# GpSimd, not VectorE, scales the output rows of 30 of 32 blocks, in two passes

## The chip, the cores and the metric

One Trainium2 chip, all 8 cores. Each core runs the same program on one of the 8 batch entries, and no core needs another's data. The metric is device time in microseconds (us) of the slowest core.

## What is computed

x is (8, 4096, 1024) float32; a core holds one batch entry, 4096 rows of 1024. One layer, then a last RMSNorm:

```python
h = rmsnorm(x, norm_g[l])
proj = jnp.einsum('bsd,de->bse', h, w_in[l])
q, k, v, z_a, u_b, v_b, z_b, g_a, g_b = jnp.split(proj, pts, axis=-1)
y_a = stick_breaking_attention(q, k, v) * jax.nn.silu(z_a)          # 8 heads x 64, causal
y_b = spatial_gating(gelu(u_b), gelu(v_b), ...) * jax.nn.silu(z_b)  # 8 groups x 64
merged = sigmoid(g_a) * (y_a @ w_up_a[l]) + sigmoid(g_b) * (y_b @ w_up_b[l])
x = x + jnp.einsum('bsd,de->bse', merged, w_out[l])
return rmsnorm(x, final_norm_g)   # x * rsqrt(mean(x*x) + eps) * g, in float32
```

The change is in the last line: each row of x is multiplied by a number of its own, rsqrt(mean of squares + eps), and by the vector final_norm_g.

## The kernel before, in words

A core works on 4096 rows as 32 blocks of 128 rows (`NB`) and 8 tiles of 512 rows (`NT`). Three streams of work are interleaved on every engine.

- Fills, phase A (first quarter of the span): RMSNorm of x, transposes, and the projections to q, k, v and z_a.
- Fills, phase B: for each tile t, the steps v, u, z, ga/gb, s, pa/pb and o. "o" is the output projection: 8 fills per tile, two (halves `hf` of 512 columns) for each of the tile's four blocks.
- Attention: units "z" (scores to PSUM), products in a ring of 28 slots in SBUF (`dve_pr`, 128x1024 f16), scalings of four slots at once (`dve_x`, 128x4096 f16), and output matmuls.

The order on each engine is a written-out table: `PE_ORDER`, `ACT_ORDER`, `DVE_ORDER` and `SP_ORDER` are run-length strings, one letter for the next step of a stream (PE: f fill, a attention, o attention outputs; VectorE: e emptying of a PSUM bank, r rest, p product, x scaling, y end of a chain). `follow` takes one step of the named stream for each letter. They come from a planner ahead of time. Engines run their own list strictly in order and meet at semaphores. GpSimd has no table: `pool_main` is one plain sequence. SyncE (SP) issues all loads and most stores in one in-order queue.

The end of a block `blk` of the output, before the change:

1. VectorE, L1290: adds the PSUM bank of each half to `xr[blk % 3]`, a 128x1024 float32 buffer that holds the residual x. There are three such buffers.
2. ScalarE, L1030 (`act_os`): sum of squares of the row into `c_os`.
3. VectorE, L1373 (`dve_os`): mean plus eps, into `c_or`.
4. GpSimd, L1485: `c_or` to the power -0.5 (128x1).
5. VectorE, L1381 (`dve_fin`): `xr = xr * c_or * fg`, one pass of 128x1024 float32.
6. GpSimd, L1486: waits for step 5. L1487: issues the DMA of the block to `out`.
7. SP, L610 to L611 (`sp_xr`): the load of x for block blk + 3 into the same buffer waits until the store of block blk has landed. For the fourth block of a tile this load stands in SP's list at the fill "o" 3 of the same tile; the first three blocks of a tile are loaded at "z" 3.

GpSimd has for each tile two more small steps ahead of the four blocks (L1481, the variances of the spatial gating, 128x16). The second half of block NB-1 ends the kernel. In VectorE's list, step 5 of block b stands after the second half of the add of block b+1, and for the last block of a tile after the third "v" of the next tile.

Of the kernel before, what the change touches and what calls it, by code (L numbers as in the profile page):

```python
# [32 lines left out]


PE_ORDER = unpacked(
    "43f2a2f2a21f2a7f2a9f2a3f2a2f2a4f2a14f2a4f2a4f2a5f2a8f2a2faoa4f2a4fo2a3f2a3fo2a4fo2a4f2a4f2a5f2a8f2a"
    "2faoa3f2a4fo2a3f2o2a3f2a3f2a3f2a2f2a6f3ao2aoa2o4f2a4f2a3f2afa3fafafa5f2a2f2a5f3o2a3f2a3f2a3f2a4f2a6f"
    "afa4faoa2faofa3f2aof2a2f2a3f2a7f2a3f2a4f2o2a3f2a3fo2a3f2a3f2a3f2a5f2a2f2a4f2o2a3fo2a3f2a3f2a2f2a2f2a"
    "3f2a6f2a3f2afo2f2ao2fo2a3fo2a3f2a2f2a2f2a5f2a5f2a2f2a2of2a3f2o2a3f2af6a3f2a4f2a2f2a4f2o2a3f2o2a3f2a"
    "3f2a2f2a2f2a6f2a2f2afo2fo2a3f2o2a3f2a2f2a4f2a3f2a5fo2a3f2o2a2f2a6f2a6f2a2fao3f2a3fo4a3f2a3f4a2o2a2fo"  # L40
    "2a2f2a3fafafa2f2a5f2o2a3f2a3f2a3f2a6f2a2f2ao3fo2a3fo2a2f2a2f2a3f3af2o2a2f2a2f2a3f2a6f2a2f2a4f2o2aof"
    "2a3f2a4f2a9faf2ao3fo2a3f2a2fafa2f2af2a4f2a2f2a4f2o2a3fo2a3f2a2f2a2f2a4f3a2f3o2a3f2a3f2a3f2a3f2a4f4ao"
    "2fo2afo2a3f2a4f2a2f2a5fa2f2afaofa3f2o2a3f2a4f2a5f2a4f2a2f2a2of2a3fo2a2f2a2f3a3fa3fa2f2a5f2o2a3fo2a3f"
    "2a3f2a3f2a4f4ao2fo2a3fo2a3f2a2f2a2f2a4faf2a3fo2a4f2o2a3f2a4f2a2f4a2f2a3f2a4f2o2a3fo2a3f2a5f2a2fafaf"
    "2a6f3ao2ao2aoao4a3f2a2fa3f2a2f2afo2fo2a3fo2a3f2a3f2a3f2a2f2a3f3af2o2a3f2o2a3f2a3f2a3f2a2f2a4f2a3f2a"
    "5fo2a3f2o2a2f2a6f2a3f2a8f2a3f2a2fao3fo2afo2aoafaf2a2f3a3fa2fafa2f2a5f2o2a3fo2a3f2a3f2a2f2a2f2a3f2a5f"
    "af2a3f2o2a3f2o2a3f2a2f3afa2f2a3f2a6f2a2f2a2foaoa3fo2a3fo2a3f2a6f2a4f2a3f2a2f2a2fao3fo2afo2ao7afa3f2a"
    "4f2a2f2afo2fo2a3fo2a3fo2a3f2a2f2a2f2a3f2a5faf2a3f2o2a3fo2afo2a3f2a2f2a3f2a3f2a6fafa2f2a2o2a2f2a3f2o"
    "2a4f2a3f2a5f2a3f2a4fa2f2ao2f2a2fo2aoao8afa5fa2fa2f2aoao2a3fa2o5f2a6fa4f4o32f")
ACT_ORDER = unpacked(  # L50
    "2re2re2rer4er5er2er3aea5er2e2ar4e2aere4are2ae2a4ere2aere2a2eae2ae3ar4aearae4aereae3a2er2a2e2a2eaeara"
    "e3ar4ae2ae4aer2a2e2ae2ae2ar10a3e3r3aeae3aer9aereaeae2ae3ara2re2a2e4aeaerarae9aerae3a2e2ar2e2ae2a2e4a"
    "e4ae4ae6a2e4ae2ae2ae2ae4ae4aeaea2e2ar2ear2e3a3r2are2ra2eae3re4ae2a2e2r2ae2aer2ae2rae13aeae3a2e4a2e4a"
    "e6aere4a2e8ar3ar2ar3a2era2era3era2e2r2aea2e2ra2eae2r2ar2a2er2arare5a3er4ae2ae7aeae2ae2ae2ae6aere2ae"
    "2ae4ae4ae8ar4ar2ar2a2e2arara3eareaererea2e2r2e2araere2re2ae3a2r3e2arae2ae7aear4a2e4ae4ae2ae2ae3arae"
    "2ae6ae7ar3ar3ar2a2ear2a3e2re2a2e2r2a4ra2eae2rer4ae2a2e2r2ae2a3er3arae6aeae3a2e4aear7a2e4a2e4ae2ae7ar"
    "ar3ar3a2e6ar2e2ara2rae2a5r3e2a2e2rer2area2e3a3erae3ae2r18a2e4a2e4aear3ae4ae4a2e4a2e8ar3ar2ar3a2era2e"
    "ara2rae3ra2e2r3eare2r3aea2e2rae4a3ear2ae3ar7aeae3a2e4a2e5arar4a2e2ae2ae8ar6ar2ara2e2ara2e2ae2r2e2a2e"
    "2ra2e2rea2e3r4ar2er3aea2erer2ae2ae16a2e4aear3a2e4ae2ae4a2e2ar4ar6ar2ar5ara2e4ar2ae2ra2era2r2e2a3e2ra"
    "2eae3r2area2e2aea2e2r2ar2are19a3e2aea3e2ae2a4e4r")  # L60
DVE_ORDER = unpacked(
    "6re3re5r4e2re2r5erer3e2re2pep4e2reprer2epep2e6repe2pe2repe2p2ererpererpep2epep2ep2erxeryx2erxerexy3p"
    "2rpy2pey2rp2e2p3eperpr2ep2erxerxexexey2pepry3pe2pep2rep3xyx2ery2rereprpe3peperp3er2pep2e2xrx2py2pe2p"
    "2e3rprerpepep2ex2erxrerx3epry2pe3pe3p2rp2exrx2erexpe2pe2pype2p2epepe2p2exex2ex4py2pepepepe2pepepep3e"
    "xexe2xpr3pryr3pe3r2pe3r2pe7rpe9rprp3r2xer2x2rp2ey3rp3rp2rp2rp2rpr3p3e2rerprpepeprp2x2e2xpr2py2p2epr"
    "2peper2pep2er2x2e2xr2py2p2eperpeprpepererexexexr2p2r2p2erprp3rp7rprxe3rxe3rprprpy3rp4rerprp3rp3rp3rp"
    "3r2xexrp2rp2rpr2p4e3rprpepexrx2eprpy4p2er2p3eprxexexr3pepepr3p2er2xe2pypeprpepeperprep2erx2r2x2erpr"
    "4p3rp7rpre6rp4rxerx4r2eyrprp3rp2rpre2rp2rp2rp2rp2rprp4e3rprx2exrexpepepr3peper3p2er3x2py2pepeperpepe"
    "pr2p2er3x2epr3pepeprepre2pe2rep2rx2e2xrp3ryp4rpre2rep8rprer2p3rp4rprprp2r2xerx2rp3re2rp2re2rp2rprp4e"
    "3r2prpe2per2x2expr3pyp2eprpep2epr2pe3xepr4p2epr3p2er2epre2xexeper2pyrerpeprprpr2pr3p2eprxe2rxex4rp3r"  # L70
    "2pre6reprprp3rp4rpe2rp3rp2rpe5rerp2xr2x2rp2ryr2p4e3rprpe2peprpxpx2expr4pepepr3pep2epr3p2er4x4pyp2epr"
    "pep2erpeprpe2pererexexexr2p2r2p2e2r3perpe9rpre4re2rprp8rp4rxer3x2rp3rey2rp2rp2rp2rper2p4e3rprpepeprx"
    "px2expr5p2epr2peper2p2ep2eprpe2xe2xprepypep2e2r2pe4peprepre2peperx2rx2e2x2rprp2r2p4rp3rpre6reper2prp"
    "3rp4rerp4rp2rp2rxer3x2rp2ry2rp2rpr2pepr3e2rpr2p2epr2pxpx2e2xperpepepr6peper3pepepre2x2e2xpr3epyrp2ep"
    "r2pe2pe2per2perpreprepxrx2r2e2xe2p3r2prp3rp3rprep3rpe3rprp4rp4rpe2rp7rx2erxe2x2rpy2rp2rp2rpr2pep3e4r"
    "4pxp3x11p4xy2er3er2er2er2er2er2erer3e2r2ere3r2e2r")
# [1150 lines left out]

# [345 lines left out]
```

## Time and profile before

| | us |
|---|---|
| median of 3 runs | 1573.98 |
| all three | 1573.98, 1564.16, 1682.6 |
| the profiled execution's own time | 1565.72 |
| its span (slowest core, core 3) | 1563.7 |
| spans of the 8 cores | 1549.3 to 1563.7 |
| PE / DVE / ACT / POOL busy in the span | 87% / 77% / 73% / 11% |

PE is TensorE, DVE VectorE, ACT ScalarE, POOL GpSimd, SP SyncE. "Span" is from the first to the last instruction. An instruction shown as "L1381" is at that line of the kernel before. On DVE the next instruction can start while the last 0.1 us or so of the one before is still shown as busy, so starts of neighbours are nearer than durations say.

In the rows further down, a row by windows gives the window, its length, busy us of each engine (x instructions), the granted clock of TensorE, the DMA share and GB/s; a row of a timeline gives start, us, engine, line, operation, out<-in, shapes, and in brackets the engine's idle time before and what ended it; a row of a group gives busy us, mean ns, and idle time before it by releaser; a row of waits gives us in total, times, longest.

### The profile page before, as it was taken

The page shows a single profiled execution, that of the slowest core. Times are in us where ns is not written, and L with a number is a line of the kernel's source. Part 1 is how long each engine was busy: PE and PEld are TensorE (multiplying, and loading weights), DVE is VectorE, ACT ScalarE, POOL GpSimd, SP SyncE. Part 2 cuts the span into 40 slices and gives each one's busy share as a digit, 9 for nine tenths or more (in the row PEclk, how much of TensorE's full clock was granted, in tenths as well). Part 3 has the DMA queues.
Part 4 walks back from the last instruction along what each step waited for, and adds up shares of the span by engine and source line. Part 5 has one row for each costly group of instructions (what it writes and reads, how often), then busy time and mean ns, then how long its engine had stood idle before and what let it go on. Part 6 is the DMA issues. An engine that isn't in the chain of part 4 may idle for free.

```text
span 1563.7 us, 26955 instructions; the slowest of 8 cores (1549.3 to 1563.7 us)
## 1 busy us (share of the span) xinstructions
PE 1363.5 (87%) x7543; PEld 562.8 (36%) x7543; DVE 1197.8 (77%) x1677; ACT 1142.3 (73%) x1420; POOL 167.9 (11%) x164
## 2 busy tenths in 40 slices
...
GB/s 221 118 187 175 164 170 96 139 144 141 145 112 138 115 198 160 88 122 219 117 107 159 187 116 108 209 129 109 145 178 136 125 184 154 93 152 180 149 141 95
DMA packets 121647, 227.79 MB, mean 146 GB/s; under 512 B 49568, under 2 KB 85920, under 8 KB 114336
## 3 DMA queue, kind: packets, MB, share of 16 engines
...
## 4 chain that ended last, share of the span: by engine, by line
PE 51%; DMA 14%; DVE 11%; ACT 11%; issue 11%; SPq 1%; DVEq 1%; POOL 0%; ACTq 0%; POOLq 0%
PE ps L746 12%; PE lp L812 7%; PE ps L846 6%; PE ps L769 5%; PE ps L699 5%; DVE ring L1400 5%; PE ps L779 4%; DMA U<-x 4%; ACT ring L1042 4%; PE ps L739 3%; DMA dv_s<-U 3%; PE lp L828 2%; DMA y_s<-za 2%; DMA U<-w_in 2%; ACT L L1052 2%
## 5 line engine op out<-in xcount | busy, mean ns | idle before, releaser
L1042 ACT ACTIVATE ring<-lp 128x1024 f16<-128x1024 f32 x576 | 565.3, 1028 | 174.9 <-PE lp L812 137.4
L1392 DVE TENSOR_TENSOR ring<-ring 128x1024 f16<-128x1024 f16 x500 | 342.6, 687 | 87.1 <-ACT ring L1042 75.0
L1400 DVE TENSOR_TENSOR ring<-ring,X 128x4096 f16<-128x4096 f16 x144 | 325.3, 2286 | 46.0 <-ACT X L1058 45.9
L746 PE MATMUL ps<-U 128*128 128x512 bf16 x1024 | 248.1, 386 | 12.0 <-DVE U L1132 5.4
L812 PE MATMUL lp<-q,kT 64*128 64x512 bf16 x1152 | 213.6, 415 | 30.7 <-ACT ring L1042 23.4
L699 PE MATMUL ps<-U 128*128 128x512 bf16 x768 | 185.0, 392 | 11.2 <-DMA U<-w_in 3.7
L846 PE MATMUL ps<-ring,dvb 128*64 128x512 f16 x1152 | 152.2, 394 | 31.8 <-DVE ring L1400 30.5
L746 PEld LDWEIGHTS ps<-U 128*128 128x128 bf16 x1024 | 94.5, 99 | 147.2 <-issue 49.3
L769 PE MATMUL ps<-U 128*128 128x512 bf16 x512 | 127.0, 388 | 13.8 <-DVE U L1315 7.3
L812 PEld LDWEIGHTS lp<-q,kT 64*128 64x128 bf16 x1152 | 67.7, 138 | 169.1 <-issue 166.5
L779 PE MATMUL ps<-U 128*128 128x512 bf16 x512 | 121.0, 385 | 6.7 <-DMA U<-w_s 5.9
L739 PE MATMUL ps<-U 128*128 128x512 bf16 x512 | 118.7, 383 | 2.6 <-ACT U L913 2.5
L1485 POOL TENSOR_TENSOR st<-st,nh 128x1 f32<-128x1 f32 x32 | 27.2, 849 | 808.3 <-DVE st L1373 808.1
L699 PEld LDWEIGHTS ps<-U 128*128 128x128 bf16 x768 | 72.2, 100 | 106.2 <-issue 34.4
L846 PEld LDWEIGHTS ps<-ring,dvb 128*64 128x64 f16 x1152 | 59.3, 111 | 115.5 <-issue 83.9
L1285 DVE TENSOR_TENSOR U<-ps,U 128x512 f16<-128x512 f32 x116 | 77.5, 686 | 26.3 <-PE ps L769 25.4
L1058 ACT ACTIVATE X<-lp 128x1024 f16<-128x1024 f32 x76 | 75.7, 1017 | 25.4 <-PE lp L828 25.3
L828 PE MATMUL lp<-L,cstb 128*128 128x512 f16 x272 | 74.2, 396 | 21.7 <-ACT L L1052 21.3
L1052 ACT ACTIVATE L<-ring,tiny 128x1024 f16<-128x1024 f16 x76 | 84.4, 1142 | 1.8 <-DVE ring L1392 1.3
L769 PEld LDWEIGHTS ps<-U 128*128 128x128 bf16 x512 | 46.6, 99 | 81.8 <-issue 34.8
L779 PEld LDWEIGHTS ps<-U 128*128 128x128 bf16 x512 | 47.9, 99 | 72.8 <-issue 21.4
L1481 POOL TENSOR_TENSOR st<-st,nh 128x16 f32<-128x16 f32 x16 | 53.1, 3317 | 187.0 <-DVE st L1342 187.0
...
## 6 DMA issues: line engine op xcount, KB each, us to landing
...
```

The costliest lines, as they stand in the source:

```text
L699: ins = e.matmul(ps, lhsT=W1[:, c, col:col + 128], rhs=hT1[t % 2][:, c, :], start=(c == 0), stop=(c == 7))
L739: ins = e.matmul(ps, lhsT=w[:, c, m * 128:(m + 1) * 128], rhs=hT3[:, c, :], start=(c == 0), stop=(c == 7))
L746: ins = e.matmul(ps, lhsT=w[:, o + c * 128:o + (c + 1) * 128], rhs=hT3[:, c, :], start=(c == 0), stop=(c == 7))
L769: ins = e.matmul(ps, lhsT=w[:, o + c * 128:o + (c + 1) * 128], rhs=(ya3 if kind == "pa" else gs3)[:, c, :], start=(c == 0), stop=(c == 3))
L779: ins = e.matmul(ps, lhsT=mT3[:, c, b * 128:(b + 1) * 128], rhs=w[:, c, :], start=(c == 0), stop=(c == 7))
L812: ins = e.matmul(ps[:, hh * 512:(hh + 1) * 512], lhsT=kT[HP[hh], p, base + i:base + 128 * G:G], rhs=qb[ch % 4][HP[hh], :], start=True, sto ...
L828: ins = e.matmul(ps[:, hh * 512:(hh + 1) * 512], lhsT=nLater if j == s else nOnes, rhs=Lb[j % 3][:, hh * 512:(hh + 1) * 512], start=(j == ...
L846: ins = e.matmul(OB[HP[hh], :], lhsT=dvb[b % 2][:, r0 + i, hh * 64:(hh + 1) * 64], rhs=ring[:, slot(k), hh * 512:(hh + 1) * 512], start=fi ...
L1042: e.activation(out=ring[:, slot(k), :], in_=ZP[TICK["z", k] % 2], func=AF.Sigmoid, scale=-0.125).then_inc(a_sig, 1)
L1052: e.activation(out=Lb[s % 3], in_=ring[:, slot(kl), :], func=AF.Ln, bias=tiny).then_inc(a_ln, 1)
L1392: e.tensor_tensor(out=ring[:, slot(k), :], in0=ring[:, slot(k - 1), :], in1=ring[:, slot(k), :], op=ALU.mult).then_inc(v_pr, 1)
L1400: e.tensor_tensor(out=ring[:, k:k + 4, :], in0=ring[:, k:k + 4, :], in1=Xb[s % 4].unsqueeze(1).to_broadcast([128, 4, 1024]), op=ALU.mult). ...
```

## The change

For blocks 0 to 29, `dve_fin` is no longer called. GpSimd does its work in two instructions: the first multiplies `xr` by the per-row number (`tensor_scalar`, one tensor input), the second multiplies the product by `fg` (`tensor_tensor`, two tensor inputs), both 128x1024 float32 in SBUF and in place. Each waits for the one before it, and the store waits for the second. Blocks 30 and 31 (NB-2 and NB-1) stay as they were, with GpSimd waiting for VectorE. The four order tables are made anew, and differ from early in phase A on; the counts of letters are the same, but for 30 fewer "r" in VectorE's. The tables are cut here to their names and first lines.

```diff
 PE_ORDER = unpacked(
-    "43f2a2f2a21f2a7f2a9f2a3f2a2f2a4f2a14f2a4f2a4f2a5f2a8f2a2faoa4f2a4fo2a3f2a3fo2a4fo2a4f2a4f2a5f2a8f2a"
+    "43f2a2f3a3fa22f2a5f2a10f2a2f2a4f2a10f2a4f2a4f2a4f2a8fafa4faoa2f2a2fo2f2a2fo2a3fo2a3f2a2f2a4f2a4f2a5f"
 ACT_ORDER = unpacked(
 DVE_ORDER = unpacked(
 SP_ORDER = unpacked(
...
@@ -234,7 +234,7 @@
         sem("d_wv"), sem("a_sq"), sem("a_g"), sem("v_z"), sem("v_za"), sem("a_cp"), sem("v_in"), sem("a_sg"), sem("v_g"), sem("a_sz"), sem("v_gs"), sem("a_lsq"), sem("v_ln"),
         sem("g_vr"))
     a_za, a_sx = sem("a_za"), sem("a_sx")
-    v_yb, v_m, v_os, a_os, g_or, v_fin = sem("v_yb"), sem("v_m"), sem("v_os"), sem("a_os"), sem("g_or"), sem("v_fin")
+    v_yb, v_m, v_os, a_os, g_or, v_fin, g_fin = sem("v_yb"), sem("v_m"), sem("v_os"), sem("a_os"), sem("g_or"), sem("v_fin"), sem("g_fin")
 
 
     def c_ss(blk):
@@ -1175,8 +1175,6 @@
                     yield from ln_s1(e, t, m - 2)
                 if m == 1 and t > 0:
                     yield from dve_os(e, 4 * t - 1)
-                if m == 2 and t > 0:
-                    yield from dve_fin(e, 4 * t - 1)
             elif kind == "u":
                 yield from dve_in(e, t, 4 + m, x)
                 if m == 0:
@@ -1220,8 +1218,8 @@
                 b, hf = m // 2, m % 2
                 if hf == 0 and b > 0:
                     yield from dve_os(e, 4 * t + b - 1)
-                if hf == 1 and b > 0:
-                    yield from dve_fin(e, 4 * t + b - 1)
+                if hf == 1 and 4 * t + b - 1 == NB - 2:
+                    yield from dve_fin(e, NB - 2)
         yield from dve_os(e, NB - 1)
         yield from dve_fin(e, NB - 1)
 
@@ -1376,8 +1374,6 @@
 
     def dve_fin(e, blk):
         e.wait_ge(g_or, blk + 1)
-        if blk == 0:
-            e.wait_ge(d_fg, 16)
         e.scalar_tensor_tensor(out=xr[blk % 3], in0=xr[blk % 3], scalar=c_or(blk), in1=fg, op0=ALU.mult,
                                op1=ALU.mult).then_inc(v_fin, 1)
         yield 1
@@ -1483,7 +1479,17 @@
                 blk = 4 * t + b
                 e.wait_ge(v_os, blk + 1)
                 e.tensor_tensor(out=c_or(blk), in0=c_or(blk), in1=nh[:, 0:1], op=ALU.pow).then_inc(g_or, 1)
-                e.wait_ge(v_fin, blk + 1)
+                if blk < NB - 2:
+                    if blk == 0:
+                        e.wait_ge(d_fg, 16)
+                    e.wait_ge(g_or, blk + 1)
+                    e.tensor_scalar(out=xr[blk % 3], in0=xr[blk % 3], scalar1=c_or(blk), scalar2=None,
+                                    op0=ALU.mult).then_inc(g_fin, 1)
+                    e.wait_ge(g_fin, 2 * blk + 1)
+                    e.tensor_tensor(out=xr[blk % 3], in0=xr[blk % 3], in1=fg, op=ALU.mult).then_inc(g_fin, 1)
+                    e.wait_ge(g_fin, 2 * blk + 2)
+                else:
+                    e.wait_ge(v_fin, blk - NB + 3)
                 e.dma_start(out=out_d[blk * 128:(blk + 1) * 128, :], in_=xr[blk % 3]).then_inc(d_out[blk % 3], 16)
 
     def pool_rs(e, blk):
```

## Rows read from the trace of the kernel before

**Rows 1.** The page: busy time, and the chain that ended last by engine.
```profile
PE 1363.5 (87%) x7543; PEld 562.8 (36%) x7543; DVE 1197.8 (77%) x1677; ACT 1142.3 (73%) x1420; POOL 167.9 (11%) x164
PE 51%; DMA 14%; DVE 11%; ACT 11%; issue 11%; SPq 1%; DVEq 1%; POOL 0%; ACTq 0%; POOLq 0%
```

**Rows 2.** Busy by window: seven stretches with output blocks; last row, between them.
```profile
560.00:600.00 40.00, 36.77 (x196) 15.47 (x196) 29.78 (x39) 32.72 (x45) 4.99 (x8) 1.00 0.59 208
...
sum 280.00, PE 266.61 PEld 110.24 DVE 235.44 ACT 239.56 POOL 41.28; mean PE 38.09 PEld 15.75 DVE 33.63 ACT 34.22 POOL 5.90
...
sum 699.00, PE 609.93 PEld 243.45 DVE 590.06 ACT 523.59 POOL 46.49; mean PE 87.13 PEld 34.78 DVE 84.29 ACT 74.80 POOL 6.64
```

**Rows 3.** Groups on DVE and POOL, by form.
```profile
L1381 DVE SCALAR_TENSOR_TENSOR U<-U,st,fgs 128x1024 f32<-128x1024 f32 x32 | 40.9, 1279 | 6.3 <-POOL st L1485 6.3
...
L1485 POOL TENSOR_TENSOR st<-st,nh 128x1 f32<-128x1 f32 x32 | 27.2, 849 | 808.3 <-DVE st L1373 808.1
```

**Rows 4.** Timeline, DVE and POOL: around 60, 850 and 1016 us.
```profile
60.34 2.34 POOL L1474 TENSOR_TENSOR wsb<-ring 128x1024 bf16<-128x1024 f32 x1 [11.53 <-DMA ring<-msk]
65.36 0.15 DVE L1153 TENSOR_SCALAR st<-st 128x1 f32<-128x1 f32 x1 [7.54 <-ACT U L937]
...
850.63 0.56 POOL L1485 TENSOR_TENSOR st<-st,nh 128x1 f32<-128x1 f32 x1 [86.87 <-DVE st L1373]
...
1015.69 2.28 DVE L1400 TENSOR_TENSOR ring<-ring,X 128x4096 f16<-128x4096 f16 x1
1015.93 2.46 POOL L1485 TENSOR_TENSOR st<-st,nh 128x1 f32<-128x1 f32 x1 [14.34 <-DVE st L1373]
...
1022.22 1.28 DVE L1381 SCALAR_TENSOR_TENSOR U<-U,st,fgs 128x1024 f32<-128x1024 f32 x1
1023.41 0.69 DVE L1392 TENSOR_TENSOR ring<-ring 128x1024 f16<-128x1024 f16 x1
```

**Rows 5.** DVE in the 28 windows of 3.5 us behind each L1485: all, L1381, ring.
```profile
sum 98.00, DVE 92.43; mean DVE 3.30
...
sum 98.00, DVE 31.86; mean DVE 1.14
...
sum 98.00, DVE 35.12; mean DVE 1.25
```

**Rows 6.** The same windows: L1295 and L1301.
```profile
sum 98.00, DVE 8.25; mean DVE 0.29
...
sum 98.00, DVE 3.21; mean DVE 0.11
```

**Rows 7.** SP's and DVE's waits, by line.
```profile
SPq L610 <- DMA out<-U: 103.5, 8, 18.6
...
DVE U L1381 <- POOL st L1485: 6.3, 8, 1.5
```

**Rows 8.** Timeline: load for the fourth block (L611) and its adds (L1290), tiles 3 and 6.
```profile
998.45 0.33 SPq L611 DMA_DIRECT2D U<-x  x1
1005.63 1.28 DVE L1290 TENSOR_TENSOR U<-ps,U 128x512 f32<-128x512 f32 x2
...
1416.36 0.33 SPq L611 DMA_DIRECT2D U<-x  x1
1426.14 1.28 DVE L1290 TENSOR_TENSOR U<-ps,U 128x512 f32<-128x512 f32 x2
```

**Rows 9.** The chain that ended last: a piece of tile 3, and from 1545 us.
```profile
998.45 6.68 DMA U<-x
...
1545.15 1.30 DVE U L1381
1546.99 2.97 DMA out<-U
1550.03 3.42 DMA U<-x
1553.71 1.29 DVE U L1290 x2
```

More of the change, by code:

```diff
@@ L35 @@
 PE_ORDER = unpacked(
-    "43f2a2f2a21f2a7f2a9f2a3f2a2f2a4f2a14f2a4f2a4f2a5f2a8f2a2faoa4f2a4fo2a3f2a3fo2a4fo2a4f2a4f2a5f2a8f2a"
[L37 to L49, printed above, removed]
-ACT_ORDER = unpacked(
[L51 to L60, printed above, removed]
@@ L61 @@
-DVE_ORDER = unpacked(
[L62 to L76, printed above, removed]
@@ new lines @@
+    "43f2a2f3a3fa22f2a5f2a10f2a2f2a4f2a10f2a4f2a4f2a4f2a8fafa4faoa2f2a2fo2f2a2fo2a3fo2a3f2a2f2a4f2a4f2a5f"
+    "3ao2aoa2o10f2a2f2a4fafa3f2a2f2a3f2a7f2a3fa2fa2f2o2afo2a3fo2f2a5f2a3f2a2f2a7f2a2f2a5f3o2a3f2a3f2a3f2a"
+    "4fafa6f2a4f2afo4f2aof2a3fo2a2f2a3f2a7f2a2f2a4f2o2a3f2a3fo2a3f2a3f2a3f2a5f2a2f2a4f2o2a3fo2a3f2a3f2a2f"
+    "2a2f2a3f2a6f2a3f2afo2f2ao2fo2a3fo2a3f2a2f2a2f2a5f2a9f2a2f2a4f2o2ao2ao8a3f2a3f2a2f2a5f2o2a3f2o2a3f2a"
+    "3f2a2f2a2f2a6f2a2f2afo2fo2a3f2o2a3f2a2f2a4f2a3f2a5f2o2a3fo2a2f2a6f2a6f2a2fao3f2a3fo4a3f2a3f4a2o2a2fo"
@@ new lines @@
+    "2a2f2a3fafafa2f2a5f2o2a3f2a3f2a3f2a6f2a2f2ao3fo2a3fo2a2f2a2f2a3f3a2f2o2a3f2a3f2a3f2a6fafa2f2a2o2ao2a"
+    "4f2a3f2a10faf2ao2fo2a3f2a5f2a2f4a5f2a2f2a5f2o2a3fo2a3f2a2f2a2f2a5fa2f2a3f2o2a3fo2a3f2a3f2a3f2a3fafa"
+    "3fo2a4f2o2a3f2a3f2af2a6f2a7fa2f2afoa2fa2fo2ao4a4f2a6f4a2o2ao3a2fafa2f3a4fa2f2a3f2o2a3fo2a3f2a3f2a3f"
+    "2a4f4aof2o2a3f2a3f2a2f2a2f2a4faf2a3fo2a4f2o2a3f2a4f2a2f4af2a2f2a5f2o2a3fo2a6f2a3f2a2fafafafa5f3aoaoa"
+    "o2ao3a3f2a2f3a5f2af2a3fo2a3f2o2a3f2a3f2a2f2a2f2a3f3a2f3o2a3fo2a3f2a3f2a3f2a2f2a4f2a3f2a5f2o2a3fo2af"
@@ new lines @@
+    "2a2f2a2f2a3f2a9fa2f2ao3fo2afo2aoafaf2a2fafa2f2af2a3f2ao2f4ao2aof2a2f2a2f2a3f2a4f3a3f2o2a3f2o2a3f2a3f"
+    "2a3f2a3f2a3f2a4f4ao2fo2afo2ao2a3f2a4f2a4f2a4f2a2f2afa6f3o2afo2a2fa2fa6f2a3f2a3f2a2fafa3f3afao3f2aof"
+    "3ao2ao2a2fa2f2a3f2a5faf2a3f2o2a3f2o2a3f2a3f2a3f2a3f2a3f2a6f4ao2ao2ao2a4fo7f2a4f2a2f4a2fa4f2a4f3o2aoa"
+    "2fa6f2a2f2a2fafafafa4f2af2a3f2ao6fo2a4f2o2a3f2a6fa6f4o32f")
+ACT_ORDER = unpacked(
+    "2re2re2rer4er5er2er3ae2aea4er3ere2a2e2aere2are2ae2a3e2aere2aere2a2eae3aer5araeae5aer2ae2ae2a2er2a2e"
+    "9ara3e2ae2aer2ae6aereae3a2e6aer2ae2re3aerae2ae2ar6aeaere3a2e3ar2a2rea2e4aer2aeaer9aereae3ae2ar2e2ae"
+    "2a2e4ae4ae4ae6a2e4ae2ae2ae2ae4ae4aeaea2e2ar2ear2e3a3r2are2ra2eae3rear2e3a2e2are3reae19aeae3a2e4a2e4a"
+    "e6aere4a2e8ar3arar4a2ear2era3era2e2r2aea2e2ra2eae2r2ar2a2er2arare5a3er4ae2ae7aeae2ae2ae2ae6aere2ae2a"
+    "e4ae4ae6ar2ar5ara2e4a2r2a3eaera2e2r2e2rea2e2araere2re2ae2a2r2e2aere2ae9aear2ae2ae2ae2ae4a2e2ar2ae2ae"
+    "2ae7ar3ar2ar4a2ear2era3erae2r2aera3ra3ea3r6aer2e2area2e5a2e2r14a2e2ae2ae2ae2ar2ae6ae4a2e4ae2ae7arar"
+    "3ar3a2e6ar2ar2e2ae2r2a4r2erea2eae3r2area2e2area2e4aerer18a2e2ae2ae2ae2ar4ae4ae2ae2ae2ae2ae8ar3arar4a"
+    "2e2a2r2e3a2r2are4r3e2aera2e3re5a2e3area2eaer2ae6ar10ae2ae6a2e2ae2ae3arar2ae2ae2ae6ae9ar2ar2ar4a2e2ar"
+    "2ere3a2erar2era3e2ra2ea3r2a2r2e2area2eaer6a2e12ae2ae4aer2ae2ae2ae2ae2ae2ae3ar5ar8a2rar3a2e5a2rarera"
+    "2e2a2e2ra3e2ra2eae3r2area2e2area2e2a2rare7a2eaeae2a2e2ae2a5e4r")
```

22 lines of the change are left out of this document (19 added, 3 removed).

## The prediction

> **What bounds the kernel now.** I read the page first: TensorE is busy for 87% of the span, VectorE 77%, ScalarE 73%, GpSimd 11%, and the chain that ended last lies on TensorE for 51% and on VectorE for 11% [rows 1]. The reader is to see that VectorE is a second engine with modest weight, and that GpSimd has room. A share of the whole span says little about the place of the change, so I then read busy time by window. Output blocks are finished in seven stretches of 40 us (tiles 0 to 6, from 560, 708, 845, 985, 1130, 1265 and 1405 us) and at the end. In these TensorE is busy for 266.6 of 280 us, 95%, and VectorE for 235.4, 84%; between them it is 87% and 84% [rows 2]. So where the change acts TensorE is nearly full, and VectorE has 45 of 280 us left. Third, the groups, for prices [rows 3]; fourth, the timeline, for what VectorE and GpSimd do to each other [rows 4]; last, where the stores of the blocks lie on a chain [rows 8, 9].
>
> **What is removed.** Thirty passes of VectorE, each shown as 1.28 us, but the next instruction starts 23.41 - 22.22 = 1.19 us later [rows 3, 4]. That is 35.7 us of VectorE work, of which 28 x 1.19 = 33.3 us lie in the seven stretches. With it goes VectorE's waiting for the power step, 6.3 us in all [rows 7]. A block is also no longer scaled when VectorE's list comes to it, but as soon as GpSimd has its power.
>
> **What is added on GpSimd.** For 30 blocks, a pass with one tensor input and one with two. The second has a near row: 128x1024 float32 times float32 took 2.34 us, inside 7.5 us in which VectorE was idle [rows 4]. The first has none. It lies between a 128x1 step (0.56 us undisturbed) and those 2.34 [rows 4]; it moves the same elements with one input fewer, so I take the middle, 1.45 us, and keep both ends. Both passes: 3.8 us (2.9 to 4.7), 30 x 3.8 = 114 us on an engine that is busy for 168 of 1564 us [rows 1]. The new waits (each pass for the one before, the store for the second) hold up GpSimd alone. Queued behind them are the next block's power and the next tile's two variance steps, for which VectorE's normalising waits; GpSimd sat idle for 808 us ahead of 24 power steps [rows 3], so I cost that at nothing before the end. If that cover were gone it would be up to 3.8 us a tile.
> The Trainium skill (GPSIMD Engine Reference, "Engine selection") calls one-input work "roughly line-rate". My estimate from its 1.2 GHz is 1024 / 1.2 = 0.85 us, which would make the pair 3.2 us. No row here shows it.
>
> **What the new passes do to VectorE.** This is the disputed term. The rows show one direction: the power step takes 0.56 us undisturbed, and 2.46 us when it starts 0.24 us after a 2.28 us scaling with two SBUF inputs (L1400); it ended 0.42 us after the scaling did [rows 4]. So a GpSimd read of SBUF waited out a VectorE instruction with two SBUF inputs. No row shows the other direction, as GpSimd's one long pass ran while VectorE was idle. The bounds are zero (VectorE never waits) and the full time of both passes. I take the symmetric case, nearest to the 2.46: a VectorE instruction with two SBUF inputs waits until the GpSimd pass is done. How often is one at hand? In the 28 windows of 3.5 us behind the power steps, where the passes will lie, VectorE was busy for 92.43 of 98 us, 31.86 of it the passes that go. Of the other 60.6 us, 35.12 (ring) + 8.25 + 3.21 = 46.6 us, or 77%, are instructions with two SBUF inputs [rows 5, 6]. So a block costs VectorE 0.77 x 3.8 = 2.9 us and gives back 1.19: net +1.7 us, 28 x 1.7 = 48 us more VectorE time in the seven stretches. In the last tile its work beside the passes is the adds with one input in PSUM, which I leave at nothing.
> The Trainium skill (SBUF — State Buffer, "Who interferes with whom") states that rule: the port pair that the two share is "an exclusive lock", held for the whole instruction, against VectorE instructions with two SBUF inputs when GpSimd reads SBUF. The trace agrees for GpSimd as the loser (2.46 us for 0.56). It speaks against this change: by it the passes cost VectorE more than they save.
>
> **From VectorE time to kernel time.** VectorE can be 94% busy (92.4 of 98 us [rows 5]), which is 264.1 of 280 us. It had 235.4 [rows 2] and gets 48: 19.3 us don't fit. Between the stretches both engines have 13 to 16% left [rows 2], and the ring lets attention run behind by up to 28 units, so part is made up; the bounds are none and all of it. I take half: +9.7 us.
>
> **The fourth block's load.** In each tile the store of block 4t frees the buffer into which block 4t+3 is loaded, and SP waits for it with everything behind it in its queue (103.5 us in 8 waits [rows 7]). The adds of that block start 7.2 and 9.8 us after the load's issue in tiles 3 and 6 [rows 8], and in tile 3 the load itself, 6.68 us, is on the chain [rows 9]. Taking 6.7 us for every load, the seven have 2.1, 1.8, 1.6, 0.5, 1.2, 2.5 and 3.1 us to spare (tiles 3 and 6 are [rows 8]). The store now comes after 3.8 us of passes in place of 1.3, so 2.5 us later (1.6 to 3.4, and more where a pass waits for VectorE): 0.4 + 0.7 + 0.9 + 2.0 + 1.3 = 5.3 us of VectorE held up at the head of its list. Half of it again: +2.7 us (0 to 12).
>
> **The end.** Here that chain is bare: the pass of block 28 (1545.15, 1.30), its store (issued 1546.99, landed after 2.97), the load of block 31 (3.42), the last adds at 1553.71 [rows 9]. +2.5 us (1.6 to 3.4). Behind it on GpSimd stand block 29's power and passes, then block 30's power, at about 1554.5, for which VectorE waits ahead of its last adds; the load lands at about 1556, so this second chain is just covered.
>
> **The tables.** A new order moves attention earlier or later by some units. No row prices it. It can gain as well as lose; I put 8 us either way on it, half a per cent, as a guess for the range alone.
>
> **The sum.** Against the profiled execution's own time: 1565.7 + 9.7 + 2.7 + 2.5 = 1580.6, say 1581 us. That execution is near the lowest of the three runs (1564.16) and 8 us under the median, 1573.98; I compare with the 1565.7. About 2% is what a measurement of this kernel can tell from no change: faster is under 1534, slower over 1597.
>
> **Rivals.**
> A, VectorE becomes the bound (slower). All of its losses pass through, as TensorE is 95% busy in the stretches and can't catch up: 1565.7 + 48 + 5.3 + 2.5 = 1622. With passes of 4.7 us a block costs 0.77 x 4.7 - 1.19 = 2.4 us, 28 x 2.4 = 67, and 1641. For it: VectorE is 84% busy there already. Against it: its share of the chain is 11%. It decides from 54% passed through, (1597 - 1565.7 - 2.5) / 53.3.
> B, relief. VectorE doesn't wait for GpSimd's reads, or hardly. It gives back 33.3 + 6.3 = 39.6 us; half of it on the path, 1565.7 - 19.8 + 2.7 + 2.5 = 1551. For it: no row shows VectorE delayed. Against it: the wait in the other direction is plain. With all of the 39.6 through, 1531.
> C, nothing moves but the end: losses and savings on VectorE both vanish in slack, 1568.
>
> **Chances.** Forecast (waits both ways, partly made up, 1572 to 1597): 0.48. A: 0.20. B within 2%: 0.16, B over 2%: 0.04. C: 0.12. So faster 0.04, within 2% 0.76, slower 0.20. The range runs from B's 1551 less part of the tables' 8 us to the lower half of A's cases: 1546 to 1612.
>
> **What the new profile would show.** Two new POOL groups of 30, at about 1.45 and 2.34 us, longer where they start behind a scaling. If the symmetric case holds, some products and scalings are stretched or follow gaps of 1 to 3 us that no semaphore explains, all beside POOL's passes; VectorE's busy time and gaps in the seven stretches rise by about 48 us. If B holds, VectorE's busy time falls by about 38 us (30 x 1.28) and durations stay. The fourth block's adds come later after the first block's power. I am wrong if both passes together take much over 4.7 us, if the new tables move more than the passes do, or if TensorE absorbs 7 us more of VectorE a tile.

## The result

Slower. The ratio to the kernel before is 1.0216, 95% interval 1.0166 to 1.0266; forecast was 1581 / 1565.7 = 1.010, range 0.987 to 1.030. Three of the changed kernel's five runs had a die at a lower clock and are left out; the other two took 1611.67 us (profiled) and 1600.63 us. The same kernel on another chip gave 1.030 (1.0234 to 1.0365). The interval reaches under 2%, so whether the loss passes 2% is not settled by the first comparison; that the kernel is slower is.

The page of the changed kernel, busy time and chain, against [rows 1]:

```profile
PE 1380.0 (86%) x7543; PEld 568.3 (35%) x7543; DVE 1210.3 (75%) x1647; ACT 1145.1 (71%) x1420; POOL 340.9 (21%) x224
PE 54%; DMA 11%; ACT 11%; DVE 10%; issue 9%; POOL 3%; SPq 1%; DVEq 0%; ACTq 0%; POOLq 0%
```

TensorE is busy for 16.5 us more with the same 7543 matmuls. VectorE, rid of 30 passes of 1.28 us (38.4 us), is busy for 12.5 us more: 50.9 us came back elsewhere (46.0 if counted from e4 below, which has the new tables and next to no passes: 1210.3 - 1164.3). GpSimd has 173 us more.

The groups that changed, against [rows 3] (busy us, mean ns, idle before and what ended it):

```profile
L1388 DVE TENSOR_TENSOR ring<-ring 128x1024 f16<-128x1024 f16 x500 | 370.7, 743 | 120.4 <-ACT ring L1042 109.2 <-DVE ring L1388 0.9
L1396 DVE TENSOR_TENSOR ring<-ring,X 128x4096 f16<-128x4096 f16 x144 | 332.8, 2338 | 57.1 <-ACT X L1058 57.1
...
L1486 POOL TENSOR_SCALAR U<-U,st 128x1024 f32<-128x1024 f32 x30 | 99.8, 3328 | 5.2 <-POOL st L1481 5.2
L1489 POOL TENSOR_TENSOR U<-U,fgs 128x1024 f32<-128x1024 f32 x30 | 74.3, 2478 | 4.5
```

Of the same four the view of tiles, with the least, median and longest in ns and the stretch of time; the first two lines are the products and scalings of the kernel before:

```profile
L1392 DVE TENSOR_TENSOR ring<-ring x500: 677/686/709, 76.5 to 1506.8; 128x1024 f16<-128x1024 f16 x167
L1400 DVE TENSOR_TENSOR ring<-ring,X x144: 2279/2284/2294, 168.2 to 1519.2; 128x4096 f16<-128x4096 f16 x144
...
L1388 DVE TENSOR_TENSOR ring<-ring x500: 673/686/2864, 78.5 to 1545.6; 128x1024 f16<-128x1024 f16 x167
L1396 DVE TENSOR_TENSOR ring<-ring,X x144: 2276/2284/4439, 166.5 to 1558.0; 128x4096 f16<-128x4096 f16 x144
...
L1486 POOL TENSOR_SCALAR U<-U,st x30: 2846/2867/6439, 560.5 to 1591.5; 128x1024 f32<-128x1024 f32 x30
L1489 POOL TENSOR_TENSOR U<-U,fgs x30: 2339/2354/3208, 563.5 to 1594.5; 128x1024 f32<-128x1024 f32 x30
```

The medians of VectorE's products (L1388) and scalings (L1396) are what they were; single ones are four times, or twice, as long. The one-input pass (L1486) takes 2.85 us at least, more than the two-input one (L1489, 2.34).

What one pass does to VectorE, in the timeline (start us, duration us, engine, line; in brackets the idle time before). Around 581 us a one-input pass, around 1469 us a two-input pass:

```profile
580.52 2.85 POOL L1486 TENSOR_SCALAR U<-U,st 128x1024 f32<-128x1024 f32 x1 [0.17 <-POOL st L1481]
580.66 1.51 DVE L1293 SCALAR_TENSOR_TENSOR U<-U 128x512 f16<-128x512 f16 x1 [0.75 <-ACT U L913]
582.09 0.41 DVE L1299 TENSOR_TENSOR U<-U 128x512 f16<-128x512 f16 x1
...
1468.76 2.34 POOL L1489 TENSOR_TENSOR U<-U,fgs 128x1024 f32<-128x1024 f32 x1
1468.78 2.86 DVE L1388 TENSOR_TENSOR ring<-ring 128x1024 f16<-128x1024 f16 x1 [0.22 <-ACT ring L1042]
```

The product of 0.686 us, started 0.02 us behind the two-input pass, took 2.86: it was held for 2.18 of the pass's 2.34 us. The instruction of 0.684 us beside the one-input pass took 1.51 and ended at 582.17, so it ran from about 581.48: it was held until 0.97 us into a pass of 2.85, and the next two-input instruction (582.09) ran at its usual 0.41 us while the pass still went on. A one-input pass holds VectorE at its start only; e9 below has nothing but such passes.

What that does to TensorE. The timeline around 724 us:

```profile
719.79 4.37 DVE L1396 TENSOR_TENSOR ring<-ring,X 128x4096 f16<-128x4096 f16 x1
...
724.31 1.16 PE L846 MATMUL ps<-ring,dvb 128*64 128x512 f16 x8 [3.09 <-DVE ring L1396]
```

The windows there, with columns as in [rows 2] (the granted clock is the third number from the end):

```profile
716.00:722.00 6.00, 5.23 (x29) 2.10 (x27) 4.75 (x4) 5.59 (x8) 5.68 (x3) 1.00 0.44 117
722.00:724.00 2.00, 0.00 (x0) 0.00 (x0) 2.00 (x1) 1.99 (x3) 1.42 (x3) 1.00 1.03 406
724.00:728.00 4.00, 3.05 (x18) 1.13 (x20) 4.00 (x5) 1.82 (x3) 3.83 (x2) 0.64 1.00 365
728.00:732.00 4.00, 4.00 (x21) 1.32 (x18) 3.69 (x5) 3.65 (x6) 3.85 (x2) 0.51 0.88 296
732.00:736.00 4.00, 4.00 (x27) 1.81 (x26) 2.81 (x5) 2.09 (x5) 1.34 (x3) 1.00 0.37 146
```

A scaling held for 2.09 us keeps TensorE waiting for 3.09 us; behind that pause its granted clock is 0.64 over 4 us and then 0.51 over 4 us, which is about the lower of its two levels, 1.2 GHz of 2.4, before it is back at 1.00. Here the wait is paid a second time in slower matmuls.

The end, against [rows 9], and the first power step of tile 0, against [rows 4]:

```profile
559.72 0.56 POOL L1481 TENSOR_TENSOR st<-st,nh 128x1 f32<-128x1 f32 x1 [87.87 <-DVE st L1371]
...
1583.43 0.55 POOL L1481 TENSOR_TENSOR st<-st,nh 128x1 f32<-128x1 f32 x1 [71.91 <-DVE st L1371]
1584.15 2.85 POOL L1486 TENSOR_SCALAR U<-U,st 128x1024 f32<-128x1024 f32 x1 [0.17 <-POOL st L1481]
1587.15 2.35 POOL L1489 TENSOR_TENSOR U<-U,fgs 128x1024 f32<-128x1024 f32 x1
...
1598.05 0.58 POOL L1481 TENSOR_TENSOR st<-st,nh 128x1 f32<-128x1 f32 x1
1598.74 1.28 DVE L1377 SCALAR_TENSOR_TENSOR U<-U,st,fgs 128x1024 f32<-128x1024 f32 x1 [8.78 <-POOL st L1481]
1599.94 1.28 DVE L1288 TENSOR_TENSOR U<-ps,U 128x512 f32<-128x512 f32 x2
```

From the last tile's first power step to the end of the span it was 1563.7 - 1544.5 = 19.2 us before and is 1610.0 - 1583.4 = 26.6 us: +7.4. VectorE sits for 8.78 us ahead of block 30's pass, for a power step queued behind the passes of block 29, and its last adds stand behind it. From tile 0's first power step to tile 7's it was 978.8 us before (565.68 to 1544.49, same groups of the trace), and is 1023.7.

### The profile page after: what moved, and what is told of

Read it like the earlier page. It is cut to its first block, busy times and chain, and to the rows that moved or that the text cites. A ratio compares the mean times of both kernels' runs of the same rounds, so it can differ in the third digit from the quotient of the medians.

```text
span 1610.0 us, 27015 instructions; the slowest of 8 cores (1570.4 to 1610.0 us)
## 1 busy us (share of the span) xinstructions
PE 1380.0 (86%) x7543; PEld 568.3 (35%) x7543; DVE 1210.3 (75%) x1647; ACT 1145.1 (71%) x1420; POOL 340.9 (21%) x224
## 4 chain that ended last, share of the span: by engine, by line
PE 54%; DMA 11%; ACT 11%; DVE 10%; issue 9%; POOL 3%; SPq 1%; DVEq 0%; ACTq 0%; POOLq 0%
PE ps L746 12%; PE ps L699 7%; PE lp L812 7%; PE ps L846 6%; PE ps L769 6%; DVE ring L1396 5%; ACT ring L1042 4%; PE ps L739 3%; DMA dv_s<-U 3%; PE ps L733 3%; PE ps L779 3%; PE lp L828 3%; DMA U<-w_in 2%; DMA U<-x 2%; PE ps L702 2%
## 5 line engine op out<-in xcount | busy, mean ns | idle before, releaser
L1388 DVE TENSOR_TENSOR ring<-ring 128x1024 f16<-128x1024 f16 x500 | 370.7, 743 | 120.4 <-ACT ring L1042 109.2
L1396 DVE TENSOR_TENSOR ring<-ring,X 128x4096 f16<-128x4096 f16 x144 | 332.8, 2338 | 57.1 <-ACT X L1058 57.1
L1481 POOL TENSOR_TENSOR st<-st,nh 128x1 f32<-128x1 f32 x32 | 27.8, 870 | 739.6 <-DVE st L1371 739.2
L846 PE MATMUL ps<-ring,dvb 128*64 128x512 f16 x1152 | 157.4, 406 | 30.5 <-DVE ring L1396 29.4
L746 PEld LDWEIGHTS ps<-U 128*128 128x128 bf16 x1024 | 94.2, 99 | 149.1 <-issue 53.9
L699 PEld LDWEIGHTS ps<-U 128*128 128x128 bf16 x768 | 72.0, 99 | 109.2 <-issue 35.9
L1486 POOL TENSOR_SCALAR U<-U,st 128x1024 f32<-128x1024 f32 x30 | 99.8, 3328 | 5.2 <-POOL st L1481 5.2
L1058 ACT ACTIVATE X<-lp 128x1024 f16<-128x1024 f32 x76 | 76.0, 1019 | 26.6 <-PE lp L828 26.5
L1497 POOL TENSOR_TENSOR st<-st,nh 128x1 f32<-128x1 f32 x32 | 26.6, 830 | 276.7 <-DVE st L1153 276.7
```

The source lines that it names most:

```text
L699: ins = e.matmul(ps, lhsT=W1[:, c, col:col + 128], rhs=hT1[t % 2][:, c, :], start=(c == 0), stop=(c == 7))
L746: ins = e.matmul(ps, lhsT=w[:, o + c * 128:o + (c + 1) * 128], rhs=hT3[:, c, :], start=(c == 0), stop=(c == 7))
L846: ins = e.matmul(OB[HP[hh], :], lhsT=dvb[b % 2][:, r0 + i, hh * 64:(hh + 1) * 64], rhs=ring[:, slot(k), hh * 512:(hh + 1) * 512], start=fi ...
L1388: e.tensor_tensor(out=ring[:, slot(k), :], in0=ring[:, slot(k - 1), :], in1=ring[:, slot(k), :], op=ALU.mult).then_inc(v_pr, 1)
L1396: e.tensor_tensor(out=ring[:, k:k + 4, :], in0=ring[:, k:k + 4, :], in1=Xb[s % 4].unsqueeze(1).to_broadcast([128, 4, 1024]), op=ALU.mult). ...
L1486: e.tensor_scalar(out=xr[blk % 3], in0=xr[blk % 3], scalar1=c_or(blk), scalar2=None, op0=ALU.mult).then_inc(g_fin, 1)
```

## The experiments

Theory P says that the passes make the loss, theory T that the new tables do. All ratios are to the kernel before, run on the same chip. "Seven tiles" is the time from tile 0's first power step to tile 7's in the profile of the slowest core, "VectorE" its busy time on the page; without its 30 passes and with nothing held it is 1165.6 us (e3). The edits are given in short, with `...` for what is left out. Of these kernels e3, e4, e6, e7 and e9 leave rows wrongly scaled or unscaled, as their texts say, and serve for their time alone.

| kernel | tables | ratio, 95% interval | VectorE us | seven tiles us |
|---|---|---|---|---|
| before | old | 1 | 1197.8 | 978.8 |
| changed | new | 1.0216, 1.0166 to 1.0266 | 1210.3 | 1023.7 |
| e1, VectorE scales | new | 1.0107, 1.0050 to 1.0164 | 1199.2 | 999.4 |
| e2, GpSimd scales | old | 1.0181, 1.0140 to 1.0222 | 1215.4 | 1006.3 |
| e3, 16 columns | old | 0.9969, 0.9939 to 0.9999 | 1165.6 | 978.0 |
| e4, 16 columns | new | 1.0030, 0.9985 to 1.0076 | 1164.3 | 991.9 |
| e6, late, no hold | old | 1.0022, 0.9980 to 1.0063 | 1165.5 | 983.1 |
| e7, hold, early store | old | 1.0156, 1.0096 to 1.0215 | 1208.4 | 1002.9 |
| e8, both two-input | old | 1.0340, 1.0267 to 1.0414 | 1239.8 | 1026.7 |
| e9, both one-input | old | 1.0078, 1.0040 to 1.0115 | 1182.8 | 987.0 |
| e12, four pieces | old | 1.0181, 1.0142 to 1.0221 | 1193.1 | 1003.1 |

**e1.** The new tables with VectorE's pass; its 30 steps are put back into VectorE's table.

```diff
+                if hf == 1 and b > 0: yield from dve_fin(e, 4 * t + b - 1)   # all blocks, and at "v" 2
-                    e.tensor_scalar(...)  -  e.tensor_tensor(...)            # GpSimd's passes
+                e.wait_ge(v_fin, blk + 1)
```

> The new tables with the old work: VectorE scales all 32 blocks in one pass, its 30 steps put back into the new VectorE table at their old distance behind the step before. If the passes of GpSimd are the cause of the 2.2% (theory P), the ratio to the kernel before is 0.995 to 1.005. If the new order is (theory T), it is 1.015 to 1.025 with no pass on GpSimd, and the first power step of tile 3 and later comes 8 to 45 us later than before.

1.0107: between the two theories. The new order costs about 1% with no pass on GpSimd at all. Power steps of tiles 4 and 5 (first blocks) in this kernel:

```profile
1146.05 0.56 POOL L1487 TENSOR_TENSOR st<-st,nh 128x1 f32<-128x1 f32 x1 [97.10 <-DVE st L1375]
1303.91 0.56 POOL L1487 TENSOR_TENSOR st<-st,nh 128x1 f32<-128x1 f32 x1 [99.22 <-DVE st L1375]
```

157.9 us apart, where the kernel before has 1271.06 - 1136.00 = 135.1; the last interval between first power steps (1444.23 to 1569.79) is 9.3 us shorter than before. So the new tables put more time into the middle tiles and less into that before the last. Which of the moved steps costs it was not tried.

**e2.** The old tables with the new work; 30 steps are taken out of VectorE's table and nothing else.

> The old tables with the new work: GpSimd's two passes for blocks 0 to 29, the 30 steps taken out of the old VectorE table and nothing else moved. Theory P: 1.015 to 1.03 (VectorE delayed by the passes, some 50 us of stretched instructions, and about 7 us more at the end). Theory T: 0.995 to 1.005, but for the 7 us at the end.

1.0181, as theory P has it. **e3** and **e4** take both passes down to 16 columns:

```diff
-  out=xr[blk % 3], in0=xr[blk % 3], ...            in1=fg
+  out=xr[blk % 3][:, 0:16], in0=xr[blk % 3][:, 0:16], ...  in1=fg[:, 0:16]
```

> As the one before, with both passes on 16 columns of 1024, so that rows are left unscaled in columns 16 to 1023 for blocks 0 to 29. VectorE is relieved and GpSimd holds nothing for long. Theory P: 0.98 to 0.995, below the kernel before by the relief alone (36 us of VectorE time, a third to a half of it on the path), and 35 to 50 us under the kernel with the full passes. Theory T: the same as the kernel with the full passes within 0.5%.

> The changed kernel (new tables) with both passes on 16 columns of 1024; rows are left unscaled in columns 16 to 1023 for blocks 0 to 29. Theory P: 0.98 to 0.995. Theory T: 1.01 to 1.02, as the new order stays.

Full against short passes: 1.0181 - 0.9969 = 2.1% with the old tables, 1.0216 - 1.0030 = 1.9% with the new, about 33 and 29 us. So the passes are most of the loss. The whole relief of VectorE is worth 0.3% (0.0 to 0.6 by its interval), less than P expected, and e3 came out just above P's range. e4 missed the ranges of both theories: the new order costs 0.6% here. VectorE's products and scalings in the groups of e2:

```profile
L1394 DVE TENSOR_TENSOR ring<-ring 128x1024 f16<-128x1024 f16 x500 | 366.4, 735 | 90.3 <-ACT ring L1044 78.8 <-DVE ring L1394 0.9
L1402 DVE TENSOR_TENSOR ring<-ring,X 128x4096 f16<-128x4096 f16 x144 | 340.1, 2388 | 48.5 <-ACT X L1060 48.5
```

And in the groups of e3:

```profile
L1394 DVE TENSOR_TENSOR ring<-ring 128x1024 f16<-128x1024 f16 x500 | 343.5, 689 | 96.3 <-ACT ring L1044 84.5 <-DVE ring L1394 1.5
L1402 DVE TENSOR_TENSOR ring<-ring,X 128x4096 f16<-128x4096 f16 x144 | 325.5, 2287 | 47.2 <-ACT X L1060 47.0
```

With the short passes the means are back at 689 and 2287 ns.

**e5.** Old tables, GpSimd's passes for blocks 0 to 27 only.

```diff
-                if blk < NB - 2:   # GpSimd scales
+                if blk < NB - 4:
```

> Old tables; GpSimd's passes for blocks 0 to 27 only, VectorE scales all four blocks of the last tile. The stretch from the first power step of the last tile to the end was 19.2 us before and 26.6 us in the changed kernel. If those 7 us are GpSimd's queue at the end, this is 6 to 8 us under the old tables with all 30 blocks (1.0181): ratio 1.013 to 1.015. If the end is set by something else, it stays at 1.018.

It has no ratio of its own. Its two lowest runs, 1593.66 and 1591.48 us, are about 7 us under the three lowest of e2, 1596.87, 1599.95 and 1602.54, on another chip. The profile shows the end plainly: from the last tile's first power step to the end it is 1592.1 - 1572.8 = 19.3 us, as before the change, where e2 has 1595.2 - 1568.6 = 26.6.

**e6 and e7** take the two sides of the passes apart: lateness of the store, and reading of SBUF. Theory H says that holding VectorE makes the loss, its rival that lateness does.

```diff
 e6, in place of the two passes:
+  e.tensor_tensor(out=pz[:, 0:14], in0=pt[:, 0:14], in1=nh[:, 0:14], op=ALU.pow)
+  e.tensor_tensor(out=pz[:, 0:12], in0=pt[:, 0:12], in1=nh[:, 0:12], op=ALU.pow)
 e7, behind dma_start of the block:
+  e.tensor_scalar(out=fg, in0=fg, scalar1=one, scalar2=None, op0=ALU.mult)
+  e.tensor_tensor(out=fg, in0=fg, in1=one.to_broadcast([128, 1024]), op=ALU.mult)
```

> Old tables; in place of the two passes GpSimd runs two powers of 128x14 and 128x12 on scratch (about 2.9 and 2.5 us, reading some 60 bytes a partition), so stores and GpSimd's queue are as late as with the passes, but SBUF is hardly read. The rows of blocks 0 to 29 are left unscaled. Theory H (VectorE waits while GpSimd reads SBUF): 1.000 to 1.006, the 7 us at the end and little more, and VectorE's products back at 687 ns in the mean. Theory L (late stores, late loads of the fourth block, the queue of SP): 1.014 to 1.02, as with the passes.

> Old tables; GpSimd issues each store right behind the power step, and then runs both passes, of the same size, on the constant vector (times one, result unchanged). The rows of blocks 0 to 29 are stored unscaled. Stores are earlier than before, the passes are all there. Theory H: 1.010 to 1.018, products stretched as with the real passes. Theory L: 0.990 to 1.000.

1.0022 and 1.0156: both in the ranges of theory H, neither in that of its rival. The powers of e6 kept GpSimd for 2.91 and 2.62 us a block and stretched nothing, though its end (1589.7 - 1564.0 = 25.7 us) is nearly as late as that of e2 (26.6). Against e3 the lateness costs 1.0022 - 0.9969 = 0.5%, 8 us, of which the end alone accounts for most. e7 is not free of lateness either: its passes stand ahead of the next power step, and its end is 1594.3 - 1569.0 = 25.3 us, where e3 has 19.1. But most of its loss lies ahead of the end, in the seven tiles, 24.9 us more than in e3, and none of its adds there waited for a load. What lateness does is seen where VectorE's adds wait for the load of the fourth block; for e6 the view of tiles has its products (least, median, longest):

```profile
L1395 DVE TENSOR_TENSOR ring<-ring x500: 675/683/694, 78.8 to 1523.5; 128x1024 f16<-128x1024 f16 x167
```

And the groups the idle time ahead of the adds:

```profile
L1293 DVE TENSOR_TENSOR U<-ps,U 128x512 f32<-128x512 f32 x64 | 43.4, 688 | 35.2 <-PE ps L782 23.4 <-DMA U<-x 11.4
```

No product takes over 694 ns. There are 11.4 us of waiting for the load, all of it ahead of the last tile, in a kernel 0.2% slower than before.

**e8 and e9** change the form of one pass each.

```diff
 e8, first pass:
-  e.tensor_scalar(out=xr[blk % 3], in0=xr[blk % 3], scalar1=c_or(blk), ...)
+  e.tensor_tensor(out=xr[blk % 3], in0=xr[blk % 3], in1=c_or(blk).to_broadcast([128, 1024]), op=ALU.mult)
 e9, second pass:
-  e.tensor_tensor(out=xr[blk % 3], in0=xr[blk % 3], in1=fg, op=ALU.mult)
+  e.tensor_scalar(out=xr[blk % 3], in0=xr[blk % 3], scalar1=c_or(blk), ...)
```

> Old tables; the first pass as a two-input multiply by the row number, broadcast along the row, in place of the one-input form with a pointer scalar, which took 2.85 us undisturbed against 2.35 for two inputs. If the length of the pass is by its form, both passes now take 2.35 us, and with 15 us less of GpSimd time VectorE's stretched time falls by about a tenth: 1.015 to 1.018. If the broadcast read costs more, the first pass is longer than 2.85 us and the ratio over 1.02.

> Old tables; the second pass is the one-input form too, again times the row number, so the rows of blocks 0 to 29 are scaled by the square of it and not by the constant vector. GpSimd is busy for longer: 2 x 2.85 us a block against 2.85 + 2.35. The traces so far have VectorE's instructions stretched by 0.85 us at most beside a one-input pass and by 2.2 us beside a two-input pass. If VectorE is held only while GpSimd reads, the stretched time falls from 52 to 15 to 20 us and the ratio from 1.018 to 1.000 to 1.007, though GpSimd works more. If the length of the passes counts, the ratio is 1.018 to 1.022.

e8 missed both ways: its first pass is the shortest of all undisturbed, and the kernel is the slowest of the study.

```profile
L1493 POOL TENSOR_TENSOR U<-U,st x30: 1892/1989/4004, 573.7 to 1606.8; 128x1024 f32<-128x1024 f32 x30
```

e9 has the longest undisturbed pair (5.7 us) and came out just over its range. VectorE's busy time above the 1165.6 of e3 is what was held: 17 us in e9, 50 in e2, 74 in e8. The products of e9, beside one-input passes only:

```profile
L1394 DVE TENSOR_TENSOR ring<-ring x500: 674/687/1558, 77.6 to 1507.0; 128x1024 f16<-128x1024 f16 x167
```

The longest is stretched by 1558 - 687 = 871 ns, where e2 has one of 2868 ns. On all eight cores of e2, products and scalings beside a one-input pass are stretched by 0.86 us at most, those beside a two-input pass by up to 2.19 us. So, as long as a pass is one instruction, what counts is how long it reads with two inputs, not how long it lasts. The seven tiles follow the held time: 9 us more than e3 for 17 held, 28 for 50, 49 for 74, and 25 for 43 in e7. That is 0.5 to 0.7 us of kernel time for each us held. The means over the eight cores of the same executions are 8, 29, 49 and 27 us. It comes from one execution each, and these differ by some us without a cause in the kernel: the first power step, ahead of which all of the old-table kernels do the same, lies between 553.5 us (e12) and 580.9 (e6). The ratios of the table give the same order, and the size of the steps is firmer in them.

**e10.** GpSimd's passes for the 14 even blocks from 0 to 26.

> Old tables; GpSimd's two passes for the even blocks from 0 to 26 only, 14 of 32, VectorE for the rest. If every pass costs about the same (holding less relief), 14 of the 28 in tiles 0 to 6 cost half of what 28 do, without the end: (1.0147 - 1) / 2, a ratio of 1.005 to 1.010. If single collisions at certain places make the loss, the ratio is near 1.000 or near 1.015.

1.0093 (1.0062 to 1.0124), in the upper part of the range for half the cost and far from 1.000 and 1.015: the loss is many like collisions, not a few bad places.

**e11.** The changed kernel again.

> The changed kernel as it is, to set the new tables beside the old ones on one chip. With the old tables the same passes gave 1.0181; with VectorE's pass the new tables cost 1.0107. If the new order costs something with the passes too, this is 1.020 to 1.028; if it was made to fit them, 1.014 to 1.019.

1.030 (1.0234 to 1.0365), above both ranges, where e2 has 1.0181 and the first comparison 1.0216. The new tables cost something with the passes too; how much, 0.4% or 1.2%, stays open.

**e12.** The second pass in four instructions of 256 columns.

```diff
+  for c in range(4):
+      e.tensor_tensor(out=xr[blk % 3][:, 256 * c:256 * c + 256], in0=xr[...same...], in1=fg[...same...], op=ALU.mult)
```

> Old tables; the second pass in four instructions of 256 columns each, without waits between them. GpSimd reads as much, but no single hold is longer than some 0.7 us, and VectorE and GpSimd can take turns. If the loss comes from single long holds of 2.2 us, it shrinks: 1.005 to 1.013 against 1.018. If it goes by the total time of reading, it stays at 1.016 to 1.020; if four instructions add dispatch and turns, more, 1.020 to 1.028.

1.0181, no gain. VectorE was held for only 27.5 us (1193.1 - 1165.6), and its longest product took 1521 ns, not 2868, yet the seven tiles are 1003.1 - 978.0 = 25.1 us longer than in e3. That is 0.9 us for each us held, more than in any other kernel, so held time alone does not tell the loss here. Its products in the view of tiles and, by group, the pieces on GpSimd:

```profile
L1394 DVE TENSOR_TENSOR ring<-ring x500: 675/691/1521, 78.1 to 1518.7; 128x1024 f16<-128x1024 f16 x167
...
L1497 POOL TENSOR_TENSOR U<-U,fgs 128x256 f32<-128x256 f32 x120 | 123.8, 1058 | 4.5
```

4 x 1.06 = 4.2 us a block, where one pass of e2 took 2.5 on the mean; an undisturbed piece takes 0.71, and each can wait for VectorE anew. The end is 1584.0 - 1556.6 = 27.4 us, 0.8 more than in e2. So the stores are later, and VectorE's adds wait more for the fourth block's load (us in total, times, longest; e12, then e2):

```profile
DVE U L1292 <- DMA U<-x: 14.3, 6, 5.8
...
DVE U L1292 <- DMA U<-x: 3.2, 2, 1.8
```

These are 11.1 us more of waiting at the head of VectorE's list, and likely part of the 25.1; how much of it reaches the kernel's time was not tried.

## Why the prediction came out as it did

The direction, slower by under or about 2%, and the mechanism were right: VectorE waits for GpSimd's reads, and part of that reaches the kernel's time. The measured time lies in the range; the second measurement, 1.030, lies at its upper edge. The likeliest value, +15 us, is less than half of the +34 that 1.0216 means, and several of its terms missed. That it came so near is partly luck: the sum held VectorE for 28 x 2.9 = 81 us where e2 shows 50, and let far less of each us through than the runs show, and these two misses offset each other.

- **The passes.** Taken at 3.8 us with an upper end of 4.7; undisturbed they take 2.85 + 2.34 = 5.2, and 3.33 + 2.48 = 5.8 on the mean, over the 4.7 beyond which the prediction said that it would be wrong. A one-input form was placed under the two-input one by analogy. It is the longer one.
- **VectorE waits for GpSimd's reads.** This was argued from the other direction alone, and e6 and e7 show it. By the Trainium skill's rule (SBUF — State Buffer, "Who interferes with whom") the port pair that VectorE and GpSimd share is held for the whole instruction. The trace agrees for the two-input pass (2.18 of 2.34 us), and does not for the one-input pass (0.97 of 2.85, and e9).
- **How much is held.** 0.77 x 3.8 = 2.9 us a block was forecast, (1215.4 - 1165.6) / 30 = 1.7 was measured in e2, as the first pass holds little. Net of the pass saved, VectorE's busy time rose by 12.5 us in the changed kernel, not by 48.
- **From VectorE time to kernel time.** This step failed: it added held and saved time on one account, and let only what did not fit into 94% of a stretch count, and half of that. With the measured net of 12.5 us it would have given nothing, and even rival A, which passes all of the net on, would have given 1565.7 + 12.5 + 5.3 + 2.5 = 1586. e3 and e2 show two different prices: 36 us saved gave back 0.3%, about 5 us, while 50 us held cost 28 us in the seven tiles. The reading that fits: a saved pass lies mostly in slack, and a hold can fall onto a scaling for which TensorE waits, with the clock falling behind the pause, as around 724 us; how many of the holds do so was not counted. TensorE's busy time, 16.5 us more for the same matmuls, is part of that: over the seven tiles the granted clock, averaged over the eight cores, is 0.965 before and in e3, 0.955 in e2 and 0.954 in e8.
- **The fourth block's load.** +2.7 us was forecast, from lateness alone; e6 has 5 us more in the seven tiles than e3 (1.8 on the mean of the eight cores) with 11.4 us of waiting. Right in kind, and in size as far as single profiles can tell.
- **The end.** +2.5 us was forecast, and the second chain, of block 30's power behind block 29's passes, called "just covered". It was not: with 5.2 us of passes it is the one that counts, +7.4 us; e5 takes it away.
- **The tables.** A guess of 8 us either way. The new tables cost 1.07%, some 17 us, without any pass (e1), 0.6% with short passes (e4 against e3) and 0.4 to 1.2% with the full ones: from under the guess to more than twice of it.
- **Rivals.** B, relief, is out: e3 puts all relief at 0.3%, and e2 is slower. A named the right effect, holds that go through, with a price per us held that was not in the sum. C, slack, is out for holds and nearly right for savings.

With the old tables the sum is now: relief -0.3%, the end 7.4 / 1570 = 0.5%, and holding 1.6%, which is what is left of 1.0181 and also what the seven tiles of e7 show against e3 (24.9 / 1570). The new tables add 0.4 to 1.2%. None of the twelve kernels beats the one before while scaling all rows; the only one under it, e3, leaves that out.
